# A transformer step on eight cores: x tiles in other places, context values between the queries, second norms on other engines

## The chip, the cores and the metric

The kernel runs on all 8 cores of one Trainium2 chip, without communication between them. Each core has its own share of the tokens and runs the same program. The metric is the device time in microseconds of the slowest core. The engines are TensorE (PE), VectorE (DVE), ScalarE (ACT), GpSimd (POOL) and SyncE (SP, here only a DMA queue). Each runs its own stream of instructions in order; they wait for each other through semaphores.

## The reference

One layer of a hybrid backbone, for context tokens and for latent tokens. For each token x of 1024 channels:

```
x += 0.5 * gate1 * SwiGLU1(mod(rmsnorm(x)))            # feed-forward, 2816 inner channels
h  = mod(rmsnorm(x)); [p | q | k | v | gates] = h @ w_in
A  = PoolMixer(p) @ w_br_pool        # 4 groups, centred mean over 2/4/8/16 positions minus the token
B  = Attn(rms(q), rms(k), v) @ w_br_att   # context: dense over 256 tokens;
                                          # latent: 8x16 neighbourhood + 512 cached context keys
x += gate2 * ((sigmoid(gA) * A + sigmoid(gB) * B) @ w_out)
x += 0.5 * gate3 * SwiGLU2(mod(rmsnorm(x)))
```

mod(h) is h * (1 + scale) + shift with vectors from the conditioning. Normed context keys and context values are outputs too.

## The kernel before

**Tokens.** A core has 1024 context tokens (tiles 0 and 1 of 512), 1024 latent tokens (tiles 2 and 3) and 256 neighbouring latent tokens (tile 4). Channels lie on the 128 partitions: a tile of x is 8 chunks of 128 channels x tokens in f32 (`XT[0..3]`, 16 KB a partition each, and `XH`), and its normed, modulated copy in bf16 is `XN`.

**Scheduling.** `build_program` runs as a Python program that emits instructions into one stream per engine; `Prog.emit` adds the semaphore waits from what is read and written, and `P.claim` hands a stretch of memory to new buffers, whose first writers then wait for all readers and writers of the old ones. What is emitted first on an engine runs first there. Interleaving is done with generators: `weave` and `weave_gen` draw pieces from a side generator in proportion to the declared costs of a main one.

**First feed-forward part** (`ff_phase`). It runs in 11 blocks of 256 inner channels. A block makes a step for each tile and one more: gate and up projections of tile s in two halves (`ff_GU`: 16 matmuls, an ACT silu, a DVE product), and the down projection of tile s-1 (`ff_DN`: 8 chunks of 2 matmuls, each evicted into x by DVE at L430). In the last block `tile_done` spills a finished x tile to memory over the SP queue (`x_spill`) and appends the tile's second norm (`norm_gen`) to a side list, from which `pump` draws two or three pieces between the chunks of the next step.

**A second norm** (`norm_gen`, L620 ff.). Eight squares of the x chunks into `XN`, by ACT and POOL in turn (`sq="pa"`); eight matmuls with a matrix of 1/1024 (`norm_stat`), into a bank of PSUM that the down projection uses too; Ln and Exp on ACT (the reciprocal root); then for each chunk a product with it (`scaled`: DVE, every fourth on POOL, `sc="vvvp"`) into one of two temporaries, and a modulation from there into `XN` (`modulated`: ACT, `mo="a"`; `"av"` alternates ACT and DVE). In the last block the norm of tile s-2 goes with step s. The last pieces of tile 3's norm and all of tile 4's are left for the mixer.

**The mixer** (`mixer`). The context queries (`qk_gen(0, "q")`: 8 groups of 8 matmuls, each with an ACT square, a matmul that sums squares by head, Ln and Exp, and a DVE eviction) are woven with what is left of the norms. Then come context keys and, chained behind them, context values (`v_gen`: 8 groups of 8 matmuls, an ACT copy to f32 that is also written out over SP, a DVE cast), woven with the pooling branch (`p_gen`: 8 groups of 8 matmuls, DVE copies, windows summed by DVE over 1024 tokens, a last DVE difference per channel group, two mixing matmuls and two ACT evictions per group). Then latent queries, keys and values are woven with context attention, and so on. Queries, keys and values are put where x tiles lay: `QT[0]` and `KT[0]` in the place of `oX[2]`, `VB[0]` in `oX[3]`, the latent ones in `oX[0]` and `oX[1]`. Later `x_reload` brings the tiles back.

**Weights** come in units of 256 columns through 8 slots, loaded over the POOL queue (L323) in the order of a plan; a load is emitted when the unit that lies in its slot is released, and stands in POOL's stream between its other work.

```
        def mixer(left):
            while left and left[0][0] <= 2:
                run_all(left.pop(0)[1])
            side = chain_gens(*[g for _t, g in left])
            ...
            weave(qk_gen(0, "q", d1, s1), 16.0, side, 40.0)
            ...
            weave(chain_gens(qk_gen(0, "k", d1, s1), v_gen(0, d1)), 30.0, p_gen(0, d1), 21.0)
```

Of the kernel before, what the change touches and what calls it, by code (L numbers as in the profile page):

```python
# [18 lines left out]
NOWN = NTOK_P + NTOK_S  # L19
# [190 lines left out]
def weave(main, total_main, side, total_side):  # L210
    m = s = 0.0
    alive = True
    for cost in main:
        m += cost
        while alive and s * total_main < m * total_side:
            try:
                s += next(side)
            except StopIteration:
                alive = False
    for _ in side:  # L220
        pass

def weave_gen(main, total_main, side, total_side):
    m = s = 0.0
    alive = True
    for cost in main:
        m += cost
        yield cost
        while alive and s * total_main < m * total_side:
            try:  # L230
                c = next(side)
            except StopIteration:
                alive = False
                break
            s += c
            yield c
    for c in side:
        yield c
# [17 lines left out]
def build_program():  # L256
# [26 lines left out]
    with es:  # L283
        arena_t = es.enter_context(nc.sbuf_tensor("arena", [128, NARENA], F32))
        psum_t = es.enter_context(nc.psum_tensor("ps", [128, 4096], F32))
        P = Prog(nc, es)
# [104 lines left out]
            for mu in range(4):  # L391
                plan(("wo", half, mu), ("wo", mu))

        for nm in ("q", "k", "p", "v"):
            plan_win(0, nm)
        for nm in ("q", "k", "v"):
            plan_win(1, nm)
# [123 lines left out]
        def claim_ff():  # L521
            P.claim(oF, 4096, [("hb", s, j) for s in range(2) for j in range(2)])
            P.claim(oF + 4096, 4096, [("sil", s) for s in range(2)])

        def claim_x(tt):
            off = oX[tt] if tt < 4 else oXH
            P.claim(off, 16384 if tt < 4 else 8192, [("x", c, tt) for c in range(8)])

        for tt in range(5):
# [8 lines left out]

        def xview(c, t0, n):
            if t0 < NOWN:  # L540
                return XT[t0 // 512][:, c, t0 % 512:t0 % 512 + n]
            return XH[:, c, t0 - NOWN:t0 - NOWN + n]

        def rx(c, t0):
# [4 lines left out]

        def load_x_tile(tt, after=None):  # L550
            t0, n, _c = TT_ALL[tt]
            dst = XT[tt] if t0 < NOWN else XH
            src = xin[:, 8 * t0:8 * (t0 + n)].rearrange("p (c t) -> p c t", c=8)
            for c in range(0, 8, 4):
                P.emit("sp", lambda e, c=c: e.dma_start(out=dst[:, c:c + 4, :], in_=src[:, c:c + 4, :]),
                       writes=[rx(cc, t0) for cc in range(c, c + 4)], deps=[after], dma_sem="x%d_%d" % (tt, c))
# [232 lines left out]
            out_toks.append(tok)  # L789

        def x_spill(tt):
            P.emit("sp", lambda e: e.dma_start(out=xs_d[:, tt * 4096:(tt + 1) * 4096],
                                               in_=XT[tt].rearrange("p c t -> p (c t)")),
                   reads=[P.R("x", c, tt) for c in range(8)], writes=[P.R("xs", tt)], dma_sem="xs%d" % tt)

        def x_reload(tt):
            claim_x(tt)
            P.emit("sp", lambda e: e.dma_start(out=XT[tt].rearrange("p c t -> p (c t)"),
                                               in_=xs_d[:, tt * 4096:(tt + 1) * 4096]),
                   reads=[P.R("xs", tt)], writes=[P.R("x", c, tt) for c in range(8)], dma_sem="xr%d" % tt)  # L800

        BASE = (0, 1024)
# [418 lines left out]
        def chain_gens(*gens):  # L1221
            for g in gens:
                for c in g:
                    yield c

        def mixer(left):
            while left and left[0][0] <= 2:
                run_all(left.pop(0)[1])
            side = chain_gens(*[g for _t, g in left])
            P.claim(oYT, 8192, [("yt", g) for g in range(4)])  # L1230
            P.claim(oS, 8192, [("qt", 1, hp, i) for hp in range(4) for i in range(8)])
            P.claim(oX[2], 8192, [("qt", 0, hp, i) for hp in range(4) for i in range(8)])
            P.claim(oX[2] + 8192, 8192, [("kt", 0, hp) for hp in range(4)])
            P.claim(oG, 2048, [("sq", s) for s in range(2)])
            P.claim(oG + 2048, 6144, [("rsq", s) for s in range(3)])
            P.claim(oG + 8192, 8192, [("knf", s) for s in range(4)])
            P.claim(oG + 16384, 8192, [("vst", s) for s in range(4)])
            d1, s1 = PsumPool(P, [0, 1, 2, 3, 4, 5], "d1"), PsumPool(P, [6, 7], "s1")
            weave(qk_gen(0, "q", d1, s1), 16.0, side, 40.0)
            P.claim(oX[3], 8448, [("vb", 0, i) for i in range(8)])  # L1240
            P.claim(oX[1] + 11616, 4096, [("kct",)])
            P.claim(oX[0], 10240, [("kt", 1, hp) for hp in range(4)])
            P.claim(oX[0] + 10240, 4224, [("vc",)])
            P.claim(oX[1], 10560, [("vb", 1, i) for i in range(10)])
            P.claim(oX[1] + 10560, 32, [("rc", s) for s in range(2)])
            P.claim(oX[1] + 10592, 1024, [("on", s) for s in range(2)])
            weave(chain_gens(qk_gen(0, "k", d1, s1), v_gen(0, d1)), 30.0, p_gen(0, d1), 21.0)
            P.emit("pool", lambda e: e.dma_start(out=VC.rearrange("p i h f -> p (i h f)"), in_=cv_d[:, :]),
                   writes=[P.R("vc")], dma_sem="vcl")
            P.emit("pool", lambda e: e.dma_start(out=KCT, in_=ck_d[:, :, :]), writes=[P.R("kct")], dma_sem="kcl")  # L1250
            d2, s2 = PsumPool(P, [4, 5, 6], "d2"), PsumPool(P, [7], "s2")
            weave(chain_gens(qk_gen(1, "q", d2, s2), qk_gen(1, "k", d2, s2), v_gen(1, d2)), 54.0, ctx_att(), 32.0)
            P.claim(oF, 8192, [("sg", s) for s in range(4)])
            d3 = PsumPool(P, [6, 7], "d3")
            kept = []
            weave(weave_gen(merge_gen(0, d3), 64.0, p_gen(1, d3, keep=kept), 23.0), 108.0, lat_att(), 96.0)
            x_reload(0)
            x_reload(1)
            d4 = PsumPool(P, [0, 1, 2, 3, 6, 7], "d4")
            for g, dt, s, _d in kept:  # L1260
                run_all(pool_mix(g, dt, s, d4))
            run_all(merge_gen(1, d4, [0]))
            run_all(wo_gen(0, d4))
            x_reload(2)
            x_reload(3)
            claim_rs()
            weave(merge_gen(1, d4, [1, 2, 3]), 64.0,
                  chain_gens(norm_gen(2, TT_ALL[0], gap=4), norm_gen(2, TT_ALL[1], gap=4)), 52.0)
            wg = wo_gen(1, d4)
            for _ in range(8):  # L1270
                next(wg)
            n3 = norm_gen(2, TT_ALL[2], sc="vvvp", gap=4)
            weave(wg, 14.0, n3, 20.0)
            return [(3, norm_gen(2, TT_ALL[3], sc="vvvp", gap=4))]
# [28 lines left out]
        def ff1_tile_done(ti):  # L1303
            if ti < 4:
                x_spill(ti)
            return norm_gen(1, TT_ALL[ti], sc="vvvp", gap=4)

        left = ff_phase(0, 0, TT_ALL, after_block=ff1_after_block, tile_done=ff1_tile_done,
                        lazy_load=load_x_tile, blk0_hook=ff1_blk0_hook, first_mod=first_mod)
# [176 lines left out]
```

How the kernel before makes its waits and increments, by code:

```python
    def replay(self, eng, engine, final_waits=()):  # L180
        for waits, fn, incspec in self.streams[eng]:
            for s, v in waits:
                engine.wait_ge(self.sems[s], v)
            ins = fn(engine)
            if incspec is not None:
                ins.then_inc(self.sems[incspec[0]], incspec[1])
        for s, v in final_waits:
            engine.wait_ge(self.sems[s], v)
```

## Time and profile before

| | us |
|---|---|
| median of 3 runs | 1688.96 (1688.82 to 1689.36) |
| profiled execution, span of the slowest core (core 3) | 1700.4 |
| profiled execution, span of core 0 / of the fastest core | 1685.8 / 1680.7 |
| PE busy, core 3 | 1536.0 (90%) |
| DVE busy, core 3 | 956.5 (56%) |
| ACT busy, core 3 | 494.2 (29%) |
| POOL busy, core 3 | 158.2 (9%) |

The profiled execution has its span per core as its time; it is a separate execution from the three timed ones, and cores 2 and 3 ran in it at a lower mean clock than the others. Times inside the trace are microseconds from the start of a core's span. In timelines a row gives start, duration, engine, line, operation, output and input with shapes, how many instructions were merged, and in brackets the idle time before it and what ended it. Line 413 is the matmul helper, 422 the ACT helper, 426 DVE's product of two tensors, 430 DVE's scalar-tensor-tensor, 436 DVE's tensor-scalar, 442 DVE's copy or cast, 603 POOL's product of two tensors.

### The profile page before, as it was taken

How to read it: one execution, taken by the hardware profiler on the slowest of the kernel's cores; microseconds unless marked ns; L12 is line 12 of the kernel's file. 1: busy time of each engine (PE TensorE's matmuls, PEld its weight loads, DVE VectorE, ACT ScalarE, POOL GpSimd, SP SyncE). 2: the span in 40 equal slices, each digit the busy share in tenths (PEclk: the TensorE clock that was granted, in tenths of full speed). 3: DMA queues.
4: the chain of work that ended last, by engine and by line, in shares of the span. 5: the costliest groups of instructions: out<-in, count | busy, mean ns of one | idle time of the engine just before them, and what ended most of it. 6: DMA issues, size and time to landing. Idle time of an engine off the chain costs nothing.

```text
span 1700.4 us, 25281 instructions; the slowest of 8 cores (1680.7 to 1700.4 us)
## 1 busy us (share of the span) xinstructions
PE 1536.0 (90%) x8548; PEld 695.4 (41%) x8548; DVE 956.5 (56%) x1646; ACT 494.2 (29%) x739; POOL 158.2 (9%) x235
## 2 busy tenths in 40 slices
PE   1689999999999995698889888999999999999998
PEld 1234444444444442243434444444334444444443
DVE  2256556555566554464546665345366666666666
ACT  2651110111111125745636566235421111111110
POOL 2131000000000012300000000021210000000000
PEclk9799999999999997787889899999999999999999
DMA  9906442345432332457225355584322222222005
GB/s 183 243 1 91 75 67 37 48 74 76 75 48 43 59 87 99 101 116 142 37 56 120 99 113 113 138 186 75 50 38 38 37 38 38 38 38 38 13 1 198
DMA packets 35788, 134.68 MB, mean 79 GB/s; under 512 B 5072, under 2 KB 5200, under 8 KB 33616
## 3 DMA queue, kind: packets, MB, share of 16 engines
q0 software_dynamic: 22560, 79.88, 30.3%
q1 hardware_dynamic: 13104, 53.18, 9.3%
q8 instruction: 73, 1.20, 0.3%
q14 instruction: 51, 0.42, 0.1%
HBM read 191.95 MB, written 20.97 MB: 125 GB/s over the span
## 4 chain that ended last, share of the span: by engine, by line
PE 79%; DVE 6%; issue 5%; ACT 4%; DMA 4%; POOL 1%; DVEq 0%; ACTq 0%; SPq 0%; POOLq 0%
PE ps L413 76%; ACT arena L422 3%; DVE arena L430 3%; PE ps L410 3%; DMA arena<-wts 3%; DVE arena L426 2%; POOL arena L603 1%; DMA arena<-xin 1%; DVE arena L436 1%; ACT L422 1%; DVEq L183 0%; DVE arena L445 0%; DVE arena L442 0%; ACTq L183 0%; POOL arena L323 0%
## 5 line engine op out<-in xcount | busy, mean ns | idle before, releaser
L413 PE MATMUL ps<-arena 128*128 128x512 bf16 (+3 forms) x7108 | 1476.7, 363 | 132.9 <-DVE arena L430 53.5
L413 PEld LDWEIGHTS ps<-arena 128*128 128x128 bf16 x7108 | 646.7, 100 | 919.6 <-issue 336.8
L430 DVE SCALAR_TENSOR_TENSOR arena<-ps,arena 128x512 f32<-128x512 f32 (+2 forms) x860 | 562.5, 714 | 89.6 <-ACT arena L422 47.1
L422 ACT ACTIVATE arena<-ps 128x512 f32<-128x512 f32 (+4 forms) x418 | 266.1, 652 | 1045.8 <-PE ps L413 526.7
L426 DVE TENSOR_TENSOR arena<-arena,ps 128x512 bf16<-128x512 f32 (+1 forms) x198 | 130.2, 658 | 411.7 <-PE ps L413 382.4
L426 DVE TENSOR_TENSOR arena<-arena 128x512 f32<-128x512 f32 (+10 forms) x196 | 141.6, 738 | 114.9 <-ACT arena L422 89.3
L323 POOL DMA_DIRECT2D arena<-wts x150 | 79.9, 536 | 1255.5 <-PE ps L413 1025.0
L422 ACT ACTIVATE arena<-arena 128x512 bf16<-128x512 f32 (+6 forms) x230 | 165.6, 748 | 86.9 <-DVE arena L426 25.0
L410 PE MATMUL ps<-arena 128*128 128x65 bf16 (+3 forms) x1440 | 80.6, 214 | 25.5 <-DVE arena L436 16.0
L603 POOL TENSOR_TENSOR arena<-arena 128x512 bf16<-128x512 f32 (+3 forms) x77 | 75.9, 1010 | 186.4 <-ACT arena L422 99.3
L410 PEld LDWEIGHTS ps<-arena 64*128 64x128 bf16 (+1 forms) x1440 | 53.5, 98 | 79.0 <-issue 69.8
L430 DVE SCALAR_TENSOR_TENSOR arena<-arena,ps 128x512 f32<-128x512 f32 x64 | 43.8, 684 | 51.0 <-PE ps L413 45.3
L436 DVE TENSOR_SCALAR arena<-ps,arena 128x64 bf16<-128x64 f32 (+1 forms) x136 | 38.0, 280 | 18.7 <-PE ps L413 3.6
L422 ACT ACTIVATE arena<-ps,arena 128x512 f32<-128x512 f32 (+2 forms) x66 | 43.5, 664 | 13.5 <-PE ps L413 12.5
L422 ACT ACT_TABLE_LOAD x25 | 32.1, 1283 | 46.2 <-PE ps L413 43.2
L442 DVE CAST arena<-ps 128x128 bf16<-128x128 f32 (+2 forms) x58 | 22.3, 391 | 19.7 <-PE ps L410 11.3
L442 DVE COPY arena<-ps 128x512 f32<-128x512 f32 x16 | 11.0, 687 | 7.1 <-PE ps L413 3.7
L442 DVE CAST arena<-arena 128x512 bf16<-128x512 f32 x16 | 6.8, 425 | 9.1 <-ACT arena L422 8.1
L430 DVE SCALAR_TENSOR_TENSOR arena<-arena 128x1024 bf16<-128x1024 f32 (+1 forms) x14 | 10.8, 770 | 1.0 <-DVE arena L426 0.2
L426 DVE TENSOR_TENSOR arena<-ps,arena 128x6 f32<-128x6 f32 (+2 forms) x20 | 3.3, 165 | 14.1 <-PE ps L413 13.1
L445 DVE RECIPROCAL arena<-ps 128x2 f32<-128x2 f32 (+1 forms) x48 | 8.0, 167 | 0.8 <-PE ps L410 0.8
L438 DVE TENSOR_SCALAR arena<-arena 128x512 bf16<-128x512 f32 x4 | 1.9, 542 | 0.1
(12 smaller groups left out, 6.1 us busy)
## 6 DMA issues: line engine op xcount, KB each, us to landing
arena<-wts POOLq DMA_DIRECT2D x150, 512.0 KB, 8.8
arena<-xin SPq DMA_DIRECT2D x8, 1024.0 KB, 13.6
xspill<-arena SPq DMA_DIRECT2D x4, 2048.0 KB, 7.0
arena<-xspill SPq DMA_DIRECT2D x4, 2048.0 KB, 14.7
yoT<-arena SPq DMA_DIRECT2D x32, 256.0 KB, 2.3
arena<-ebias SPq DMA_DIRECT2D x12, 640.0 KB, 5.1
arena<-ebias SPq DMA_DIRECT2D x8, 768.0 KB, 5.4
nkT<-arena SPq DMA_DIRECT2D x8, 256.0 KB, 2.9
```

What stands on the lines that cost most here:

```text
L323: wtok.append(P.emit("pool", lambda e: e.dma_start(out=WR[:, s, :], in_=src), writes=[wslot_res[s]], dma_sem="w%d" % s))
L410: return P.emit("pe", lambda e: e.matmul(out, lhsT=lhsT, rhs=rhs, start=start, stop=stop, skip_group_check=True), reads=reads, writes=writ ...
L413: return P.emit("pe", lambda e: e.matmul(out, lhsT=lhsT, rhs=rhs, start=start, stop=stop), reads=reads, writes=writes, inc=inc)
L422: return P.emit("act", lambda e: e.activation(out=out, in_=in_, func=func, **kw), reads=reads, writes=writes)
L426: return P.emit("dve", lambda e: e.tensor_tensor(out=out, in0=in0, in1=in1, op=op), reads=reads, writes=writes)
L430: return P.emit("dve", lambda e: e.scalar_tensor_tensor(out=out, in0=in0, scalar=scalar, in1=in1, op0=op0, op1=op1), reads=reads, writes=w ...
L436: return P.emit("dve", lambda e: e.tensor_scalar(out=out, in0=in0, scalar1=s1, scalar2=None, op0=op0), reads=reads, writes=writes)
L438: return P.emit("dve", lambda e: e.tensor_scalar(out=out, in0=in0, scalar1=s1, scalar2=s2, op0=op0, op1=op1), reads=reads, writes=writes)
L442: return P.emit("dve", lambda e: e.tensor_copy(out=out, in_=in_), reads=reads, writes=writes)
L445: return P.emit("dve", lambda e: e.reciprocal(out=out, in_=in_), reads=reads, writes=writes)
L603: return P.emit("pool", lambda e: e.tensor_tensor(out=out, in0=in0, in1=in1, op=op), reads=reads, writes=writes)
```

## The change

Four edits. (1) `xphys` puts tiles 0 and 1 (context) where tiles 2 and 3 (latents) lay and the reverse, until the reload, which uses the old places. (2) Context values are woven with the context queries, in turn, and what is left of the norms is woven with both; context keys are woven with the pooling branch alone. The weight plan follows: q, v, k, p. (3) The second norms take all squares on POOL (`sq="p"`) and modulate on ACT and DVE in turn (`mo="av"`). (4) The loop at the mixer's start runs out norms with tags up to 1.

```diff
-        for nm in ("q", "k", "p", "v"):
+        for nm in ("q", "v", "k", "p"):
             plan_win(0, nm)
...
+        xphys = [2, 3, 0, 1]
+
         def claim_x(tt):
-            off = oX[tt] if tt < 4 else oXH
+            off = oX[xphys[tt]] if tt < 4 else oXH
...
-                return XT[t0 // 512][:, c, t0 % 512:t0 % 512 + n]
+                return XT[xphys[t0 // 512]][:, c, t0 % 512:t0 % 512 + n]
...
-            dst = XT[tt] if t0 < NOWN else XH
+            dst = XT[xphys[tt]] if t0 < NOWN else XH
...
         def x_reload(tt):
+            xphys[tt] = tt
             claim_x(tt)
...
-            while left and left[0][0] <= 2:
+            while left and left[0][0] <= 1:
                 run_all(left.pop(0)[1])
...
-            weave(qk_gen(0, "q", d1, s1), 16.0, side, 40.0)
             P.claim(oX[3], 8448, [("vb", 0, i) for i in range(8)])
+            weave(weave_gen(qk_gen(0, "q", d1, s1), 16.0, v_gen(0, d1), 14.0), 30.0, side, 75.0)
...
-            weave(chain_gens(qk_gen(0, "k", d1, s1), v_gen(0, d1)), 30.0, p_gen(0, d1), 21.0)
+            weave(qk_gen(0, "k", d1, s1), 16.0, p_gen(0, d1), 21.0)
...
-            return norm_gen(1, TT_ALL[ti], sc="vvvp", gap=4)
+            return norm_gen(1, TT_ALL[ti], sq="p", sc="vvvp", mo="av", gap=4)
```

`x_spill` and `x_reload` take the place of the tile once, when they are emitted.

## Rows read from the trace of the kernel before

**Rows 1.** The page's slices, PE busy and granted clock in tenths, 40 slices.
```profile
PE   1689999999999995698889888999999999999998
...
PEclk9799999999999997787889899999999999999999
```

**Rows 2.** The list of cores: span and mean granted clock.
```profile
core 0: 1685.8 us, clock 0.963
...
core 3: 1700.4 us, clock 0.947
```

**Rows 3.** Stretches of core 0: PE, PEld, DVE, ACT, POOL busy, clock, DMA.
```profile
692.30:721.40 29.10, 20.68 (x80) 8.43 (x81) 11.99 (x20) 24.32 (x44) 8.97 (x13) 0.87 0.45 73
721.40:776.50 55.10, 48.80 (x211) 21.22 (x213) 37.50 (x59) 26.01 (x43) 3.33 (x7) 0.94 0.51 120
```

**Rows 4.** Timeline of ACT, core 0: silus, Ln, square of keys, value copy.
```profile
617.47 0.60 ACT L422 ACTIVATE arena<-ps 128x512 f32<-128x512 f32 x1 [4.58 <-PE ps L413]
622.65 0.60 ACT L422 ACTIVATE arena<-ps 128x512 f32<-128x512 f32 x1 [4.58 <-PE ps L413]
...
653.07 0.60 ACT L422 ACTIVATE arena<-ps 128x512 f32<-128x512 f32 x1 [5.86 <-PE ps L413]
...
673.82 0.38 ACT L422 ACTIVATE arena<-ps 128x256 f32<-128x256 f32 x1 [4.30 <-PE ps L413]
...
690.80 0.69 ACT L422 ACTIVATE arena<-ps,arena 128x512 f32<-128x512 f32 x1 [2.42 <-PE ps L413]
...
723.14 0.58 ACT L422 ACTIVATE arena<-ps 128x512 bf16<-128x512 f32 x1
...
774.95 0.60 ACT L422 ACTIVATE arena<-ps 128x512 f32<-128x512 f32 x1 [2.48 <-PE ps L413]
```

**Rows 5.** Stretches of core 0, PE alone: busy, granted clock, DMA share, GB/s.
```profile
646.80:652.20 5.40, 5.39 (x14) 0.52 0.14 49
652.20:655.50 3.30, 2.45 (x11) 1.00 0.00 0
```

**Rows 6.** Timeline of PE, core 0: the statistic, queries, and the last mixing.
```profile
646.81 7.89 PE L413 MATMUL ps<-arena 128*128 128x512 bf16 x23 [3.97 <-DVE arena L430]
...
699.49 0.74 PE L413 MATMUL ps<-arena 128*128 128x512 bf16 x2 [3.50 <-ACT arena L422]
...
716.24 3.85 PE L413 MATMUL ps<-arena 128*128 128x512 bf16 x10 [3.23 <-ACT arena L422]
...
770.32 6.29 PE L413 MATMUL ps<-arena 128*128 128x512 bf16 x18 [4.94 <-DVE arena L430]
```

**Rows 7.** Timeline of POOL, core 0: s7 with squares, and what follows tile 3.
```profile
641.06 5.26 POOL L603 TENSOR_TENSOR arena<-arena 128x512 f32<-128x512 f32 x5 [3.10 <-DVE arena L430]
...
698.89 1.27 POOL L603 TENSOR_TENSOR arena<-arena 128x512 f32<-128x512 f32 x1 [2.82 <-ACT arena L422]
700.10 1.66 POOL L323 DMA_DIRECT2D arena<-wts x3
701.75 2.33 POOL L603 TENSOR_TENSOR arena<-arena 128x256 bf16<-128x256 f32 x4
```

**Rows 8.** The page's groups: VectorE's modulation as the first norm has it.
```profile
L438 DVE TENSOR_SCALAR arena<-arena 128x512 bf16<-128x512 f32 x4 | 1.9, 542 | 0.1
```

**Rows 9.** Timeline of DVE, core 0: first products of tiles 0 to 3.
```profile
633.69 0.69 DVE L426 TENSOR_TENSOR arena<-arena 128x512 f32<-128x512 f32 x1 [0.98 <-ACT arena L422]
...
637.36 1.15 DVE L426 TENSOR_TENSOR arena<-arena 128x512 f32<-128x512 f32 x1 [0.45 <-ACT arena L422]
...
656.49 0.69 DVE L426 TENSOR_TENSOR arena<-arena 128x512 f32<-128x512 f32 x1 [1.00 <-ACT arena L422]
...
677.03 0.69 DVE L426 TENSOR_TENSOR arena<-arena 128x512 f32<-128x512 f32 x1 [1.90 <-ACT arena L422]
...
692.31 1.29 DVE L426 TENSOR_TENSOR arena<-arena 128x512 f32<-128x512 f32 x2 [0.59 <-ACT arena L422]
```

**Rows 10.** Groups of DVE, core 0, from 721.4 to 771: busy, mean ns.
```profile
L442 DVE CAST arena<-arena 128x512 bf16<-128x512 f32 x15 | 6.3, 426 | 2.4 <-ACT arena L422 1.5
...
L430 DVE SCALAR_TENSOR_TENSOR arena<-arena 128x1024 bf16<-128x1024 f32 x4 | 4.9, 1220 | 0.4 <-DVE arena L426 0.2
```

More of the change, by code:

```diff
@@ L791, in x_spill @@
         def x_spill(tt):
-            P.emit("sp", lambda e: e.dma_start(out=xs_d[:, tt * 4096:(tt + 1) * 4096],
-                                               in_=XT[tt].rearrange("p c t -> p (c t)")),
+            src = XT[xphys[tt]].rearrange("p c t -> p (c t)")
+            P.emit("sp", lambda e: e.dma_start(out=xs_d[:, tt * 4096:(tt + 1) * 4096], in_=src),
                    reads=[P.R("x", c, tt) for c in range(8)], writes=[P.R("xs", tt)], dma_sem="xs%d" % tt)
         def x_reload(tt):
+            xphys[tt] = tt
             claim_x(tt)
-            P.emit("sp", lambda e: e.dma_start(out=XT[tt].rearrange("p c t -> p (c t)"),
-                                               in_=xs_d[:, tt * 4096:(tt + 1) * 4096]),
+            dst = XT[tt].rearrange("p c t -> p (c t)")
+            P.emit("sp", lambda e: e.dma_start(out=dst, in_=xs_d[:, tt * 4096:(tt + 1) * 4096]),
                    reads=[P.R("xs", tt)], writes=[P.R("x", c, tt) for c in range(8)], dma_sem="xr%d" % tt)
```

## The prediction

> **What bounds the kernel now.** I read the page's slices first [rows 1]: TensorE (PE) is at 9 tenths nearly everywhere, and the dent lies in slices 15 to 18, where the granted clock falls too. Then the list of cores [rows 2]: core 3, which the page shows, runs at a lower mean clock than core 0, so I take all durations from core 0 (1685.8 us); the median of the timed runs, 1688.96 us, is 3.2 us above that, and I add the sum of my terms to this median. The stretches of core 0 [rows 3] say what fills the dent: while the queries are projected, ACT is busy 24.3 of 29.1 us and PE 20.7; while keys, values and pooling run, PE is busy 48.8 of 55.1 us and DVE 37.5. Last the engines' own timelines, since all four run their streams strictly in order of emission: who is late is read from who stands behind whom.
>
> A full-clock matmul of 512 columns costs 0.216 us: silu to silu 5.18 us, 24 matmuls apart [rows 4]. After a wait of some microseconds PE works at the lower clock level, 1.2 GHz (0.52 granted from 646.8 to 652.2), and is back at 2.4 GHz behind that [rows 5]: 0.43 us a matmul for 5.4 us, a loss of about 2.7 us for each long wait.
>
> In the last block of the first feed-forward part, each step hides one second norm, and PE stops once in each at that norm's statistic. Today, at 646.81, it waits for VectorE's first eviction of the step [rows 6], which stands behind ACT's modulations and a table load. GpSimd's (Pool's) four squares of that tile end at about the same time: 641.06+5.26 = 646.32 [rows 7]. So two chains run level; the change shortens one and lengthens the other.
>
> **Part 1: all eight squares on Pool, half the modulations on VectorE.** s0 to s7 are the eight scaled products, m0 to m7 the modulations; s3 and s7 are Pool's; with two temporaries each s(c) waits for m(c-2). ACT loses four squares and four modulations a tile; VectorE gains four modulations of 0.54 us [rows 8]; Pool gains four squares of 1.0 us (1.27 for s7 and four squares fill the 5.26 us [rows 7]). Pool's squares of a tile stand behind s7 of the tile before. I lay out one step from its s0 in VectorE's order, with 0.61 to 0.66 for each product or eviction: s0, eviction 4, s1, s2, m1 end at +3.0; Pool's s3 runs to +4.3; eviction 5 and s4 (1.15 us beside Pool's product [rows 9]) to +4.8; m3, s5, s6, eviction 6, m5 to +7.8; s7 to +9.1; eight squares to +17.1. Today s7 ends at +8.6 (633.69 to 642.33). The last statistic matmul then ends at +17.6, at the lower clock, since PE got one matmul per microsecond before it.
> - Tile 1: from s0 at 633.69 the statistic is done at 651.3, eight gate matmuls at 0.43 follow, silu at 654.9 against 653.07 [rows 4]: +1.8 us.
> - Tile 2 (gate on 256 columns, 1.7 us): silu at +19.4 against 673.82-656.49 = 17.3 [rows 4, 9]: +2.1 us.
> - Tile 3: Ln at +17.7 against 690.80-677.03 = 13.8 [rows 4, 9]: +3.9 us.
>
> Together +7.8 us, with ACT's earlier silus hidden under Pool. Ends: +5 if the statistic drips in without a lower clock behind it, +9 if the train starts half a microsecond later in each step; below nothing only if the squares were not last, which is the rival below. Tile 0's squares stand behind nothing and cost nothing: Pool idles there today.
>
> Here the Trainium skill ("SBUF — State Buffer", section on its two separate sides) speaks against the change: GpSimd and VectorE share a port pair that one instruction holds for its whole length, against a VectorE operation with two SBUF inputs or in a two-port mode. The row agrees: a product took 1.15 us beside Pool's, 0.69 alone [rows 9]. By that rule two or three of the value casts (0.43 us [rows 10]) would hold up Pool's last squares, an estimate of +0.9 us on the sum; without it nothing is added.
>
> **Part 2: values between the queries.** Before, from tile 3's s0 (692.31) to the first key matmul (the square at 723.14 less 0.1 and 8 matmuls) take 29.0 us [rows 4, 9]; eight value groups of 8 matmuls are 13.8 us of PE elsewhere; together 42.8. After: ACT needs about 1.9 us for a query group and 0.6 for a value copy, against 3.6 us of PE, so PE no longer waits for ACT (today 3.50 and 3.23 us [rows 6]). But PE's next statistic, tile 4's, stands after q0, v0, q1. Pool reaches its squares after s7 (ends +8.5 by the order of part 1) and three weight-DMA issues (1.66 us [rows 7]), at +10.1; eight squares of 0.58 [rows 7] end at +14.8. PE is there at +7.3 and stops for 7.5 us. Then 13 groups of 1.73, seven sums of squares (1.5) and 2.7 for the clock: 41.7 us. Gain 1.1 us. Ends: -11.3 with no stop (and no clock loss), +3 if ACT is late for q0 as well. The moved values issue eight output DMAs on SP's queue ahead of the keys'; nothing on the path waits for these. k1, p0 and p1 become the three weight units that load behind s7; their issues stand 30 us ahead of use.
>
> **Part 3: keys with pooling alone.** Values were the cover under which VectorE did the pooling. Keys, pooling and mixing are 31 us of PE (16 groups of 1.73, eight sums, eight mixing matmuls). VectorE's 37.50 us in this stretch [rows 3], less eight value casts (3.4) and two query evictions (1.5), leave 32.6 of busy time; by order it starts at 3.5, waits 3.7 for the first key's reciprocal root, and works 33 us up to the last pooling difference (1.22 us [rows 10]), which ends at 40.5, or 43 where PE must wait for a bank. I take 41.5. The last mixing matmuls wait for it (today's 4.94 us, 770.32 [rows 6]); with 0.6 for them and 2.7 for the clock, 44.8 us. Before: 721.3 to the last value copy at 774.95 [rows 4], less 13.8: 39.8. Loss 5.1 us; ends 0 and +7.
>
> **Part 4: the rest.** Swapped places: the memory under the first queries and values then belonged to tiles 0 and 1, whose spill is long done; no query eviction waits for a place today (the first one waits for ACT's chain), so nothing goes; nor is anything added at the reload, which is back at the old places. Ends: -1 and +1. The loop that runs out norms with tags up to 2, now 1, finds only tags 3 and 4: step 5 pulls 24 of tile 3's 26 pieces, in both kernels. Nothing.
>
> Sum: 7.8 - 1.1 + 5.1 + 0 = +11.8 us; **1688.96 + 11.8 = 1700.8 us.**
>
> **Rivals.**
> - ACT's relief decides (faster). Mechanism: at the statistic the first eviction, not Pool, is last. For: ACT is the busiest engine from 692 to 721 [rows 3]. Then each of three steps comes 1.3 us earlier (eviction at +11.8 instead of +13.1), -4; part 2 gives -11.3, part 3 stays +5.1: 1678.8 us. Against: squares would have to end by +11.8 instead of +17.1, under 0.35 us each; they take 1.0 [rows 7].
> - The clock does not fall where matmuls drip in or wait: tile 1 and tile 2 lose 2.6 us less, parts 2 and 3 each 2.7: 1692.8 us. For: PE is not wholly idle there. Against: 0.52 after today's shorter wait [rows 5].
> - Worse: the bank waits in part 3 lower the clock twice more (+4), ACT is late for q0 (+2): 1707 us. For: the keys' banks are held until VectorE comes.
>
> **How the numbers follow.** The forecast 0.56, ACT's relief 0.17, the clock 0.13, worse 0.14. About 0.2% (3.4 us) is what a measurement can tell from no change. Faster takes all of the relief, 0.17; same 0.10 of the clock case; slower the rest, 0.73. The range 1686 to 1710 leaves out the relief and little else.
>
> **What would show it.** Right: Pool with runs of eight squares, each behind a 1.27 us product; a matmul about every microsecond before the tiles' statistics; a PE stop of 6 to 9 us some 7 us after tile 3's s0; VectorE nearly solid from the first keys to the last pooling difference, with a PE wait for it of over 5 us. Wrong: statistics that still start some 13 us after s0, or PE solid from the first query to the first key; then the time falls below 1689.

## The result, and the profile after

The changed kernel is slower, by about as much as forecast: median 1702.38 us against 1689.76 for the kernel before on the same chip, ratio 1.0067, 95% interval [1.0044, 1.0089]. The forecast was 1700.8 us.

The page's slices and the list of cores answer to [rows 1, 2]: the dent in slices 15 to 18 is deeper (5, 5, 9, 6 tenths on PE where the kernel before had 5, 6, 9, 8), and the slowest core has a span of 1699.3 us. Rows of after in this section are those of core 7, which its page shows. In them L605 is Pool's tensor-tensor line (L603 in the kernel before), L438 VectorE's modulations, L426 its products, L430 its evictions and differences.

```profile
PE   1689999999999995596889898999999999999998
...
POOL 2131000000000025400000000021210000000000
PEclk9689999999999997699999999999999999999999
```
```profile
core 0: 1694.1 us, clock 0.957
...
core 7: 1699.3 us, clock 0.954
```

Stretches of after, with the columns of [rows 3]: the last block's steps, queries with values, and keys with pooling.

```profile
634.00:702.00 68.00, 38.66 (x141) 14.47 (x139) 38.84 (x60) 20.76 (x26) 32.06 (x30) 0.71 0.22 93
702.00:743.60 41.60, 34.76 (x145) 14.47 (x144) 19.05 (x37) 22.95 (x41) 11.31 (x17) 0.86 0.43 95
743.60:792.50 48.90, 35.74 (x154) 14.87 (x154) 34.80 (x51) 21.43 (x35) 4.23 (x8) 0.93 0.51 104
```

In the first of them no engine is busy for 60% of the time, which is how a chain of dependent work looks in a profile. The timelines name its links. Pool (answers to [rows 7]): every run of nine is s7 and the next tile's eight squares.

```profile
...
642.06 9.43 POOL L605 TENSOR_TENSOR arena<-arena 128x512 f32<-128x512 f32 x9 [3.66 <-DVE arena L438]
...
690.39 9.42 POOL L605 TENSOR_TENSOR arena<-arena 128x512 f32<-128x512 f32 x9 [3.66 <-DVE arena L438]
...
709.92 1.26 POOL L605 TENSOR_TENSOR arena<-arena 128x512 f32<-128x512 f32 x1 [3.40 <-DVE arena L438]
711.12 1.68 POOL L323 DMA_DIRECT2D arena<-wts  x3
712.82 4.60 POOL L605 TENSOR_TENSOR arena<-arena 128x256 bf16<-128x256 f32 x8
```

PE (answers to [rows 6]): the first step's statistic, of which five matmuls go at once and three wait for Pool, one a microsecond, then the train; the stop at tile 4's statistic; the matmuls that wait for VectorE during keys and pooling, the last for 5.65 us.

```profile
646.66 2.39 PE L413 MATMUL ps<-arena 128*128 128x512 bf16 x5 [0.24 <-DVE arena L430]
649.63 0.38 PE L413 MATMUL ps<-arena 128*128 128x512 bf16 x1 [0.58 <-POOL arena L605]
650.63 0.38 PE L413 MATMUL ps<-arena 128*128 128x512 bf16 x1 [0.62 <-POOL arena L605]
651.63 5.52 PE L413 MATMUL ps<-arena 128*128 128x512 bf16 x17 [0.62 <-POOL arena L605]
...
708.77 0.38 PE L413 MATMUL ps<-arena 128*128 128x512 bf16 x1 [0.94 <-DVE arena L426]
713.59 0.37 PE L413 MATMUL ps<-arena 128*128 128x256 bf16 x1 [4.45 <-POOL arena L605]
...
717.56 40.70 PE L413 MATMUL ps<-arena 128*128 128x256 bf16 x180 [0.20 <-POOL arena L605]
...
773.55 4.26 PE L413 MATMUL ps<-arena 128*128 128x512 bf16 x19 [2.34 <-DVE arena L430]
...
787.97 4.56 PE L413 MATMUL ps<-arena 128*128 128x512 bf16 x11 [5.65 <-DVE arena L430]
```

ACT (answers to [rows 4]): the first step's silu, Ln of tile 3, the first square of keys, the square of the seventh key group, the first of the latent queries.

```profile
655.24 0.60 ACT L422 ACTIVATE arena<-ps 128x512 f32<-128x512 f32 x1 [11.57 <-PE ps L413]
...
700.63 0.69 ACT L422 ACTIVATE arena<-ps,arena 128x512 f32<-128x512 f32 x1 [10.54 <-PE ps L413]
...
745.41 0.60 ACT L422 ACTIVATE arena<-ps 128x512 bf16<-128x512 f32 x1
...
777.26 0.60 ACT L422 ACTIVATE arena<-ps 128x512 bf16<-128x512 f32 x1 [6.00 <-PE ps L413]
...
792.63 1.51 ACT L422 ACTIVATE arena<-ps 128x512 bf16<-128x512 f32 x2 [1.21 <-PE ps L413]
```

VectorE (answers to [rows 9, 10]): s0 of tiles 0, 1, 2 and 3; between them m7 (643.43), which waits for s7 and has eviction 7 behind it; then the sixth key's eviction, the last pooling difference.

```profile
633.91 0.69 DVE L426 TENSOR_TENSOR arena<-arena 128x512 f32<-128x512 f32 x1 [1.03 <-ACT arena L422]
...
643.43 1.17 DVE L438 TENSOR_SCALAR arena<-arena 128x512 bf16<-128x512 f32 x1 [1.51 <-POOL arena L605]
644.52 0.74 DVE L430 SCALAR_TENSOR_TENSOR arena<-ps,arena 128x512 f32<-128x512 f32 x1
...
658.94 0.69 DVE L426 TENSOR_TENSOR arena<-arena 128x512 f32<-128x512 f32 x1 [1.00 <-ACT arena L422]
...
682.25 0.69 DVE L426 TENSOR_TENSOR arena<-arena 128x512 f32<-128x512 f32 x1 [1.58 <-ACT arena L422]
...
702.15 1.29 DVE L426 TENSOR_TENSOR arena<-arena 128x512 f32<-128x512 f32 x2 [0.59 <-ACT arena L422]
...
779.33 0.75 DVE L430 SCALAR_TENSOR_TENSOR arena<-ps,arena 128x512 f32<-128x512 f32 x1 [2.67 <-ACT arena L422]
...
786.60 1.23 DVE L430 SCALAR_TENSOR_TENSOR arena<-arena 128x1024 bf16<-128x1024 f32 x1
```

From these rows I cut three phases, and read them in every kernel of this study. **Tail**: tile 0's s0 to tile 3's s0, three steps. **Q**: from there to the first square of keys on ACT. **KP**: from there to the first square of latent queries. Where nothing in them was changed, the tail repeats within 0.1 us from kernel to kernel and KP within 0.6 (53.0 to 54.0, against 53.57), so they tell edits apart where timed ratios have wide intervals. Nearly all cores of a kernel agree in each phase within 0.2 us. Core 0 of every kernel, in us:

| kernel | tail | Q | KP | sum, against before | ratio of times, 95% interval |
|---|---|---|---|---|---|
| before | 58.62 | 30.83 | 53.57 | 0 | 1 |
| after | 68.22 | 43.30 | 47.23 | +15.7 | 1.0067 [1.0044, 1.0089] |
| norms_only | 68.21 | 34.05 | 53.97 | +13.2 | 1.0108 [1.0063, 1.0153] |
| values_places | 58.69 | 40.98 | 47.67 | +4.3 | 1.0019 [1.0010, 1.0029] |
| places_only | 58.70 | 30.87 | 53.55 | +0.1 | 0.9999 [0.9990, 1.0008] |
| no_swap | 68.25 | 43.3 | 47.2 | +15.7 | 1.0053 [1.0022, 1.0084] |
| modulate_only | 61.05 | 31.97 | 53.7 | +3.7 | 1.0007 [0.9978, 1.0036] |
| pool_squares | 62.81 | 34.30 | 53.0 | +7.1 | 1.0026 [0.9994, 1.0057] |
| squares_shared | 61.13 | 41.05 | 49.2 | +8.4 | 1.0044 [1.0029, 1.0059] |
| split_values | 58.61 | 38.95 | 55.11 | +9.7 | 1.0016 [0.9990, 1.0042] |
| changed_products_dve | 65.69 | 38.85 | 47.5 | +9.0 | 1.0036 [1.0023, 1.0049] |
| pool_copies_act | 68.25 | 43.26 | 49.73 | +18.2 | 1.0092 [1.0075, 1.0108] |
| products_dve | 59.49 | 33.68 | 53.8 | +4.0 | 1.0017 [1.0008, 1.0026] |
| products_copies | 59.46 | 33.7 | 56.1 | +6.2 | 1.0036 [1.0022, 1.0049] |

In some executions of norms_only, and of the kernel before and the four others timed with it on one chip (no_swap, modulate_only, pool_squares, split_values), two cores ran 12 to 18 us longer at a lower clock, which blurs these ratios; the median span of the eight cores moves there by +9.7 (norms_only), +13.9 (no_swap), +4.3 (modulate_only), +7.3 (pool_squares) and +11.0 us (split_values), nearer to the sums.

### The profile page after: what moved, and what is told of

Its sections match the earlier page's. It is cut to its first block, busy times and chain, and to the rows that moved or that the text cites. A ratio compares the mean times of both kernels' runs of the same rounds, so it can differ in the third digit from the quotient of the medians.

```text
span 1699.3 us, 25271 instructions; the slowest of 8 cores (1694.0 to 1699.3 us)
## 1 busy us (share of the span) xinstructions
PE 1519.8 (89%) x8548; PEld 690.6 (41%) x8548; DVE 969.0 (57%) x1666; ACT 470.1 (28%) x699; POOL 177.0 (10%) x255
## 4 chain that ended last, share of the span: by engine, by line
PE 76%; DVE 7%; issue 5%; DMA 5%; ACT 3%; POOL 3%; DVEq 0%; ACTq 0%; SPq 0%; POOLq 0%
PE ps L413 74%; DVE arena L430 4%; DMA arena<-wts 3%; PE ps L410 3%; ACT arena L422 3%; POOL arena L605 3%; DVE arena L426 2%; DMA arena<-xin 1%; DMA arena<-ebias 1%; DVE arena L436 1%; ACT L422 1%; DVE arena L438 0%; DVE arena L442 0%; DVEq L183 0%; POOL arena L323 0%
## 5 line engine op out<-in xcount | busy, mean ns | idle before, releaser
L413 PE MATMUL ps<-arena 128*128 128x512 bf16 (+3 forms) x7108 | 1461.1, 360 | 147.2 <-DVE arena L430 64.8
L430 DVE SCALAR_TENSOR_TENSOR arena<-ps,arena 128x512 f32<-128x512 f32 (+2 forms) x860 | 562.9, 715 | 81.0 <-ACT arena L422 40.8
L426 DVE TENSOR_TENSOR arena<-arena,ps 128x512 bf16<-128x512 f32 (+1 forms) x198 | 130.3, 658 | 408.8 <-PE ps L413 393.9
L426 DVE TENSOR_TENSOR arena<-arena 128x512 f32<-128x512 f32 (+10 forms) x196 | 143.0, 746 | 111.3 <-ACT arena L422 84.5
L422 ACT ACTIVATE arena<-arena 128x512 bf16<-128x512 f32 (+6 forms) x190 | 142.0, 765 | 94.2 <-DVE arena L426 38.1
L605 POOL TENSOR_TENSOR arena<-arena 128x512 bf16<-128x512 f32 (+3 forms) x97 | 94.6, 1002 | 180.0 <-DVE arena L438 63.3
L430 DVE SCALAR_TENSOR_TENSOR arena<-arena,ps 128x512 f32<-128x512 f32 x64 | 43.8, 685 | 50.9 <-PE ps L413 45.2
L422 ACT ACT_TABLE_LOAD x25 | 32.1, 1283 | 46.4 <-PE ps L413 43.5
L438 DVE TENSOR_SCALAR arena<-arena 128x512 bf16<-128x512 f32 (+1 forms) x24 | 14.2, 601 | 7.1 <-POOL arena L605 7.0
L430 DVE SCALAR_TENSOR_TENSOR arena<-arena 128x1024 bf16<-128x1024 f32 (+1 forms) x14 | 10.8, 770 | 1.0
L426 DVE TENSOR_TENSOR arena<-ps,arena 128x6 f32<-128x6 f32 (+2 forms) x20 | 3.3, 166 | 13.8 <-PE ps L413 12.7
```

Of the source, the lines that this page charges most:

```text
L413: return P.emit("pe", lambda e: e.matmul(out, lhsT=lhsT, rhs=rhs, start=start, stop=stop), reads=reads, writes=writes, inc=inc)
L422: return P.emit("act", lambda e: e.activation(out=out, in_=in_, func=func, **kw), reads=reads, writes=writes)
L426: return P.emit("dve", lambda e: e.tensor_tensor(out=out, in0=in0, in1=in1, op=op), reads=reads, writes=writes)
L430: return P.emit("dve", lambda e: e.scalar_tensor_tensor(out=out, in0=in0, scalar=scalar, in1=in1, op0=op0, op1=op1), reads=reads, writes=w ...
L438: return P.emit("dve", lambda e: e.tensor_scalar(out=out, in0=in0, scalar1=s1, scalar2=s2, op0=op0, op1=op1), reads=reads, writes=writes)
L605: return P.emit("pool", lambda e: e.tensor_tensor(out=out, in0=in0, in1=in1, op=op), reads=reads, writes=writes)
```

## The experiments

**Which edit costs what.** Theory: the norms' edit (3) and the order of values (2) cost, each in its own phase; the places (1) and the loop (4) nothing. norms_only is the kernel before with edit 3 alone; values_places is after with the norms of before:

```diff
-            return norm_gen(1, TT_ALL[ti], sc="vvvp", gap=4)
+            return norm_gen(1, TT_ALL[ti], sq="p", sc="vvvp", mo="av", gap=4)   # norms_only, from before
...
-            return norm_gen(1, TT_ALL[ti], sq="p", sc="vvvp", mo="av", gap=4)
+            return norm_gen(1, TT_ALL[ti], sc="vvvp", gap=4)                    # values_places, from after
```

> The kernel before with edit 3 alone (all squares of the second norms on GpSimd, modulations on ScalarE and VectorE in turn). Theory (GpSimd's runs of eight squares, in order behind s7 of the tile before, make the statistic late): the last block of the feed-forward part is longer by about the 9.6 us seen in the trace of the changed kernel (68.2 us from tile 0's first product to tile 3's, against 58.6 before); tile 4's statistic waits for GpSimd as well, but PE was waiting for ScalarE there, so the queries end -3 to +1 us against before; time about 1689.5 + 6 to +11, 1698. Rival (the loss is only VectorE without the values as its cover; the norm edit relieves ScalarE): not above 1690.

> Edits 1, 2 and 4 without edit 3: swapped places, values between the queries, keys with pooling alone; norms as before. Theory: the last block is as before (58 to 59 us from first product to first product); from tile 3's s0 to the first key 37 to 41 us instead of 41.5 in the changed kernel and 29.0+13.8 before; keys with pooling 7 us longer than before less the values, as in the changed kernel; sum between -2 and +4 against before, about 1691. Rival (the values are the whole loss): 1698 or more.

Measured: with norms_only the whole +9.6 of the tail is there, and Q is 3.2 longer, where -3 to +1 was expected: PE waits for Pool at tile 4's statistic there too, though no values stand in Q (2.19 us at 707.23, then single matmuls up to 711.18). With values_places the tail is untouched; 13.8 us of values came into Q, which grew by 10.2, and left KP, which shrank by 5.9 only: +4.3, a little above the +4 that was the most expected. Both edits cost, each where its work stands.

places_only has edits 1 and 4 alone on the kernel before; no_swap takes the exchange of places out of after:

```diff
+        xphys = [2, 3, 0, 1]
...
-            while left and left[0][0] <= 2:
+            while left and left[0][0] <= 1:      # places_only: these, and the uses of xphys
...
-        xphys = [2, 3, 0, 1]
+        xphys = [0, 1, 2, 3]                     # no_swap, from after
```

> Edit 1 (and 4) alone: the x tiles change places, everything else as before. Theory: nothing waits for a place here, time within 1 us of before. Rival (the places of the tiles decide when the first queries can be written): 3 us or more faster than before.

> The changed kernel with the x tiles left at their old places, so that the first values are written where tile 3 lay. Theory: tile 3 is spilled and its last product done when the first value is written, so nothing is added: within 1.5 us of the changed kernel, 1701 to 1704. Rival (the swap is what lets values run between the queries): 5 us or more slower than the changed kernel.

Measured: every phase of places_only within 0.1 us of before, ratio 0.9999; no_swap's phases are those of after. The places neither cost nor buy anything, alone or under the new order.

**Inside the norms' edit.** modulate_only is before with `mo="av"`, pool_squares is before with `sq="p"`, squares_shared is after with the squares on Pool and ACT in turn:

```diff
-            return norm_gen(1, TT_ALL[ti], sc="vvvp", gap=4)
+            return norm_gen(1, TT_ALL[ti], sc="vvvp", mo="av", gap=4)           # modulate_only
+            return norm_gen(1, TT_ALL[ti], sq="p", sc="vvvp", gap=4)            # pool_squares
...
-            return norm_gen(1, TT_ALL[ti], sq="p", sc="vvvp", mo="av", gap=4)
+            return norm_gen(1, TT_ALL[ti], sq="pa", sc="vvvp", mo="av", gap=4)  # squares_shared
```

> The changed kernel with one word changed: squares on GpSimd and ScalarE in turn, modulations still on ScalarE and VectorE in turn. Theory: GpSimd's run is four squares, ends at s0 + 13.4 instead of +17.4; tile 1's and tile 2's silus come 2 to 3 us earlier than before and 4 to 5 us earlier than in the changed kernel, tile 3's Ln at about +14; the last block is 53 to 56 us from first to last first product; the stop at tile 4's statistic shrinks from 5 to about 3 us; time 1683 to 1692, middle 1687. Rival (squares do not decide, the modulations on VectorE or the values do): 1698 or more.

> The kernel before with the modulations of the second norms on ScalarE and VectorE in turn, squares as before, nothing moved. In the run with shared squares the last block took 61.1 us from tile 0's first product to tile 3's (58.6 before, 68.2 changed): VectorE's m7 waits there for GpSimd's s7 and holds the evictions behind it. Theory (that is the modulations' own price): 61 us here too, the queries end 1 to 2 us sooner since ScalarE has less to do, sum +1 to +3 against before, about 1691. Rival (the 2.5 us belong to the values or the places): 58.6 us in the last block, time at or below before.

> The kernel before with all squares of the second norms on GpSimd, modulations on ScalarE as before, nothing moved. Theory (GpSimd's run of eight squares alone makes the statistic late): s7 ends at s0 + 8.6, the run at +16.7, the last block takes 65 to 68 us, and tile 4's statistic stops PE among the queries, +2 to +3; time 1697 to 1701. Rival (the run is late only because VectorE's modulations hold s7 and the evictions): not over 62 us in the last block, time below 1693.

squares_shared missed: 1697.67 us where 1683 to 1692 was expected. With half the squares back on ACT the tail is still 2.5 longer than before, and KP is 2.0 longer than after's, mostly by PE's clock: behind the same wait of 2.34 us 19 matmuls take 5.95 us at a granted clock of 0.71 (764.93), against 4.26 us at 1.00 in after (core 0, 769.27). modulate_only, the same norm on the kernel before, has the same 61.05. So the modulations alone cost 2.4, and the squares alone 4.2 (pool_squares), between theory (+6 to +9) and rival. Q missed in both: +1.1 in modulate_only, where 1 to 2 us less was expected, and +3.5 in pool_squares, where +2 to +3 was; modulate_only's time, 1695.5, was expected at about 1691. The steps, s0 to s0, tell more than the sum:

| against before, us | step 1 | step 2 | step 3 |
|---|---|---|---|
| modulate_only | -1.9 | +1.0 | +3.3 |
| pool_squares | +0.2 | +0.6 | +3.4 |
| after | +2.2 | +2.8 | +4.6 |

Step 1 has some relief of ACT, and more of the clock. The silu of the tile before stands behind four modulations instead of eight, and comes 1.7 us earlier after s0 (642.15 is s0+9.2, against 644.54, s0+10.9). PE's statistic starts only 0.4 us earlier (s0+12.75 against s0+13.1), since evictions now stand behind m7 on VectorE. The other 1.5 us are PE's clock: before, it is granted 0.50 up to s0+18.3, behind 3.97 us of standing still; in modulate_only, where two matmuls stand in that wait, it is granted 1.00 from s0+15.0 on. That these two raised it is not shown. The same distance from s0, PE alone, core 0, of modulate_only and of before:

```profile
648.00:649.00 1.00, 1.00 (x7) 1.00 0.80 279
```
```profile
651.00:652.00 1.00, 1.00 (x4) 0.50 0.00 0
```

In step 3 the evictions decide. VectorE and PE of modulate_only, core 0, tile 2's norm (s0 at 675.43):

```profile
684.95 1.17 DVE L438 TENSOR_SCALAR arena<-arena 128x512 bf16<-128x512 f32 x1 [1.52 <-POOL arena L603]
686.04 2.70 DVE L430 SCALAR_TENSOR_TENSOR arena<-ps,arena 128x512 f32<-128x512 f32 x6
...
688.89 6.36 PE L413 MATMUL ps<-arena 128*128 128x512 bf16 x24 [0.95 <-DVE arena L430]
```

m7 waits 1.52 us for s7 on Pool and then takes 1.17 us beside Pool's first square (0.54 alone [rows 8]); six evictions stand behind it, s0+10.6 where the kernel before has its row of evictions at s0+6.6 (683.62 - 677.03), and PE's statistic stands behind these. In pool_squares it is Pool that PE waits for: its train ends 16.4 us after s0 (630.08).

```profile
637.22 9.24 POOL L603 TENSOR_TENSOR arena<-arena 128x512 f32<-128x512 f32 x9 [2.82 <-ACT arena L422]
...
646.62 4.67 PE L413 MATMUL ps<-arena 128*128 128x512 bf16 x17 [0.41 <-POOL arena L603]
```

In after s7 waits for m5 on VectorE and ends 9.4 us after s0 (642.06 + 1.26 - 633.91; the rest of the 9.43 are squares) against 8.6 before, so the squares end at s0+17.6. That is 1.2 us a step, 3.6 in three, of the 5.4 by which after's tail exceeds that of pool_squares. The silu comes 3.75 us behind the last square in step 1 and 2.54 in step 2, against 3.20 and 1.49 in pool_squares, 1.6 us in the two: about the rest.

**Values in halves.** split_values keeps the norms of before, puts four value groups between the queries and leaves four behind the keys, as a cover for pooling:

```diff
+            vg = v_gen(0, d1)
+            weave(weave_gen(qk_gen(0, "q", d1, s1), 16.0, (next(vg) for _ in range(4)), 7.0), 23.0, side, 40.0)
...
+            weave(chain_gens(qk_gen(0, "k", d1, s1), vg), 23.0, p_gen(0, d1), 21.0)
```

> Norms as in the kernel before, places swapped, but only the first four value groups between the queries and the other four behind the keys, woven with the pooling; the rest of the norms is drawn at the old rate. Theory: four groups (6.9 us of PE) fill the time in which ScalarE holds up the queries, from tile 3's s0 to the first key's square 31 to 34 us (30.8 before), and four groups keep VectorE's cover, first key's square to first latent query's 44 to 47 us (53.6 before); sum 76 to 80 against 84.4, time 1681 to 1686. Rival (the queries' time is set by PE's statistic of tile 4, so values add in full; and pooling is bound by VectorE whatever runs beside it): 38 and 47 us, no gain, 1689 or more.

Missed: 6.9 us of values in Q lengthen it by 8.1, and the 6.9 left in KP lengthen it by 7.4 over values_places. PE, core 0:

```profile
721.95 6.81 PE L413 MATMUL ps<-arena 128*128 128x512 bf16 x18 [4.14 <-ACT arena L422]
...
779.90 6.84 PE L413 MATMUL ps<-arena 128*128 128x512 bf16 x18 [7.16 <-DVE arena L430]
```

The last mixing starts 48.2 us after the first square of keys (779.90 - 731.74). With no values beside pooling it is 42.7 (values_places, 777.03 - 734.31), with all eight 47.2 ([rows 4, 6], 770.32 - 723.14). So the first four groups of values stretch pooling's chain as much as eight, and the wait for VectorE at its end stays, 7.16 us. A part is PE's clock: 20 matmuls at 755.45 take 5.87 us at a granted 0.76. What the second four add is covered; what the first four add is not. Why four delay the chain as much as eight was not tried: the order in which their pieces are drawn differs too.

**Looking for a version that keeps the gain.** changed_products_dve takes the scaled products from Pool in after, so that its squares stand behind nothing; pool_copies_act gives ACT pooling's copies; products_dve takes the products from Pool in the kernel before, and products_copies does both there.

```diff
-            return norm_gen(1, TT_ALL[ti], sq="p", sc="vvvp", mo="av", gap=4)
+            return norm_gen(1, TT_ALL[ti], sq="p", mo="av", gap=4)      # changed_products_dve, from after
...
-                        vcopy(pp[:, 2 * ti:2 * ti + 2, 8:264], bank_ap(b).rearrange("p (s l) -> p s l", s=2),
-                              [banks[b]], [rp])
+                        actv(pp[:, 2 * ti:2 * ti + 2, 8:264], bank_ap(b).rearrange("p (s l) -> p s l", s=2),
+                              AF.Copy, [banks[b]], [rp])                # pool_copies_act, from after
...
-            return norm_gen(1, TT_ALL[ti], sc="vvvp", gap=4)
+            return norm_gen(1, TT_ALL[ti], gap=4)                       # products_dve, products_copies, from before
```

> The changed kernel with all scaled products of the second norms on VectorE: the eight squares stay on GpSimd, but no s3 and s7 stand in front of them there. Theory (the squares are late because they queue behind s7 of the tile before): each square starts when its chunk is evicted, the statistic waits for an eviction again; the last block 54 to 60 us from tile 0's first product to tile 3's instead of 68.2, the stop at tile 4's statistic nearly gone, first key's square 35 to 39 us behind tile 3's s0 instead of 43.3; time 1683 to 1691. Rival (eight squares at 1.0 us are too slow for GpSimd whatever stands before them): 66 us or more in the last block, 1698 or more.

> The changed kernel with the eight evictions of the pooling projection on ScalarE instead of VectorE (5 us of VectorE's work out of the stretch of keys and pooling). Theory (VectorE bounds that stretch since the values left it): first key's square to first latent query's 42 to 43.5 us instead of 47.2, time 4 to 5 us under the changed kernel, about 1698. Rival (the stretch is set by the chain of the last group alone, or by PE's banks): 46 us or more, no change against the changed kernel.

> The kernel before with all scaled products of the second norms on VectorE, nothing else. Theory (GpSimd's two products of 1.27 us stand in the chain from Exp to the next silu, twice 0.8 us of ScalarE's waiting): m7 ends 2 us earlier after s0, the last block 52 to 56 us instead of 58.6, time 1682 to 1687. Rival (VectorE is as late as GpSimd was: evictions and port): 58 us or more, no gain.

> The same as the run before this, and the eight evictions of the pooling projection on ScalarE. Theory: last block 52 to 56 us; keys, pooling and values 50 to 52 us instead of 53.6, since the pooling's last difference comes sooner; time 1679 to 1685, faster than before and changed. Rival (with values as cover VectorE's load does not count): 53.5 us, time as in the run before.

changed_products_dve: 1695.07 us, better than after. Q fell to 38.85 as expected. Pool no longer stops PE at tile 4's statistic, but PE waits there for ACT, 4.32 us at 709.25. The tail missed: 65.69 where 54 to 60 was expected. Pool's train of nine is gone too: the first four squares of a tile still run together, behind four evictions, and each of the second four stands alone, behind the eviction of its chunk, beside VectorE's work. Timelines of Pool and VectorE, core 0:

```profile
635.44 1.35 POOL L605 TENSOR_TENSOR arena<-arena 128x512 bf16<-128x512 f32 x1 [5.30 <-DVE arena L430]
```
```profile
635.21 2.12 DVE L426 TENSOR_TENSOR arena<-arena 128x512 f32<-128x512 f32 x2
...
639.77 1.27 DVE L438 TENSOR_SCALAR arena<-arena 128x512 bf16<-128x512 f32 x1
...
645.63 0.75 DVE L430 SCALAR_TENSOR_TENSOR arena<-ps,arena 128x512 f32<-128x512 f32 x1
```

Two products take 2.12 us beside Pool's square and 1.28 alone, and eviction 7, at 645.63, comes 11.7 us after s0 (633.94); in after, behind m7, it is 10.6 (644.52 - 633.91). VectorE, with two more products a tile, has become the last engine of the step.

pool_copies_act missed the other way: KP 49.73 instead of 42 to 43.5. ACT, core 0, waits with the copies of each next group for VectorE's last difference of the group before, which still reads the buffer; the keys' Ln and Exp stand behind the copies in ACT's order, and VectorE then waits for these.

```profile
757.53 1.08 ACT L422 ACTIVATE arena<-ps 128x512 f32<-128x512 f32 x2 [4.67 <-DVE arena L430]
...
766.90 1.08 ACT L422 ACTIVATE arena<-ps 128x512 f32<-128x512 f32 x2 [3.36 <-DVE arena L430]
```

products_dve and products_copies missed as well: 52 to 56 us of tail expected, 59.5 measured, and KP 56.1 with the copies on ACT. Why the tail did not gain is not shown; the first eviction of the next step comes only 0.3 us earlier after s0 (s0+11.9 against 12.2), and step 3 is 0.9 longer. No version beat the kernel before.

## Why the prediction was right

- **Part 1**, +7.8 forecast, +9.6 measured (steps of 25.0, 23.3, 19.9 us against 22.8, 20.5, 15.3: +2.2, +2.8, +4.6). The mechanism is the one laid out: squares end at s0+17.6 (forecast 17.1), matmuls come one a microsecond, silu at s0+21.3 (forecast 21.2). The end of +9 was named for a train that comes half a microsecond later in each step, and so it did. Two things were laid out otherwise. The clock was to be low for the statistic's last matmuls; they are granted full clock (0.38 us at 649.63 and 650.63), and it falls behind them, to 0.50. And all was put down to Pool's squares: the modulations carry a part through s7 (it ends at s0+9.4; 9.1 was forecast, 8.6 measured before), and alone they cost 2.4 by another path, m7 and the evictions behind it, which the layout lacked, since it stopped at m5. In after the statistic's end waits for Pool behind that.
- **Part 2**, -1.1 forecast. In the same accounting Q with its values went from 30.83 + 13.8 = 44.6 to 43.3: -1.3. PE stopped from 709.15 to 717.56, 8.4 us with seven single matmuls in it, 7.0 us after tile 3's s0; forecast 7.5 us at +7.3. The end of -11.3, no stop, was not reached without one either: Q is 38.85 in changed_products_dve, -5.8 by the same accounting, with a stop that is ACT's and no longer Pool's.
- **Part 3**, +5.1 forecast, +7.4 measured (53.57 - 13.8 = 39.8 to 47.2). This is the mis-sized term. (By its own figures, 44.8 less 39.8, it would be 5.0.) The first key matmul stands at 743.6 (745.41 less 1.83), and the last mixing starts 44.4 us later, where 41.5 was taken and 43 named as the end for bank waits. The rows show these waits: PE waits 2.34 us at 773.55 for VectorE's eviction, so the seventh key's square comes at 777.26 after 6.00 us without work for ACT, and VectorE itself stands still for 2.67 us before 779.33. VectorE is waiting for what it held up.
- **Part 4**, nothing: shown by places_only and no_swap.
- **The sum.** The terms measure 9.6 - 1.3 + 7.4 = 15.7 us, 3.9 more than forecast, and the time rose by 12.6 only. About 3 us come back later, and the forecast had not asked for it. They come back behind two stops of PE in the latent tokens' attention. Stretches of 5 us at the same distance from the first latent query (145 to 155 us), core 0, of before and then of after, with the columns of [rows 3]:

```profile
921.71:926.71 5.00, 1.14 (x28) 1.00 (x29) 4.01 (x12) 2.23 (x3) 0.00 (x0) 0.84 0.17 31
926.71:931.71 5.00, 4.78 (x23) 1.82 (x22) 2.53 (x7) 0.38 (x1) 0.00 (x0) 0.50 0.00 0
```
```profile
933.36:938.36 5.00, 1.56 (x34) 0.97 (x32) 4.47 (x12) 2.54 (x3) 0.00 (x0) 0.97 0.48 79
938.36:943.36 5.00, 4.86 (x33) 2.13 (x33) 2.71 (x9) 0.38 (x1) 0.00 (x0) 0.69 0.00 0
```

PE stops in both, but behind the stop it is granted 0.50 before and 0.69 after, and does 33 matmuls in place of 23. From the first latent query to the end core 0 takes 909.1 us before and 905.7 after; in all, six cores of before take 908.7 to 909.4 (the other two 916) and the eight of after 905.7 to 907.5. ACT's operations, matched in order on core 0, place it: after's lie 0.7 us behind before's ahead of this stop and 0.9 behind it, 1.6 ahead at a second stop (behind it PE is granted 0.57 before and 0.78 after, 180 to 190 us from the first latent query), 2.6 ahead at 220 us. So the clock carries a part; why it returns earlier stays open. norms_only has a short rest too (904.7), but modulate_only a long one (909.5) with a clock between the two. Of places_only, with 0.50 behind the first stop on all its cores, three cores have 905.6 to 905.8 and five 908.1 to 909.2. So a short rest does not follow from one edit, nor from this clock alone. That 1700.8 forecast came so near to 1702.4 measured is to that extent luck: two errors of 3 to 4 us cancelled.
- **The rivals.** ACT's relief did not decide: in modulate_only one step of three is 1.9 us shorter, most of it by the clock, and the three together are 2.4 longer. The clock did fall, to 0.50 behind the matmuls that come one at a time. "Worse" was right that the banks' waits cost something in part 3, in part only.

Of the four signs named ahead, three are in the rows: runs of nine on Pool, a matmul a microsecond, a stop of 8.4 us (6 to 9). The fourth is there in part: PE waits for VectorE for 5.65 us (over 5), but VectorE, which was to be nearly solid, waits 2.95 us before 752.59 and 2.67 us before 779.33, and is busy for 34.80 us of 48.90. A sign named for being wrong, a statistic that still starts 12 to 13 us after s0, is in the rows as well: it starts at s0+12.75 (646.66), behind an eviction. It did not refute the mechanism, since its last three matmuls wait for Pool, and its end decides.

## What to carry to other kernels

Before moving work to an idle engine, write out both engines' streams in order for one step and look at what the moved work stands behind: eight squares cost nothing by Pool's busy time of 9% and, by their place behind s7, 4.2 us in the tail and 3.5 among the queries. Look as well at what then stands behind the moved work: a modulation that waits for Pool holds up an eviction that waits for nothing. Work that covers another engine's chain can be moved only at the price of that chain: KP without its 13.8 us of values, where nothing else in it was moved, was 4.4 to 6.4 us shorter, and no more.

## What the runs showed of the hardware

- An operation of VectorE with one tensor input was held up beside Pool, too: m7 took 1.17 us against 0.54. The Trainium skill ("SBUF — State Buffer", section on its two separate sides) lets the shared pair be taken against a VectorE operation with two SBUF inputs or in a two-port mode. The trace agrees if this one runs in such a mode, which no row shows. The value casts, for which the prediction worked out 0.9 us by that rule, were not tested in after: none of them stands beside Pool's squares there (the nearest, 0.50 us at 712.18, ended before the first, at 712.82). Where one did, it paid: a cast of 0.43 us alone took 1.49 us in values_places, and 1.80 in split_values. Core 0 of values_places:

```profile
702.78 2.53 POOL L605 TENSOR_TENSOR arena<-arena 128x256 bf16<-128x256 f32 x4
703.36 1.49 DVE L442 CAST arena<-arena 128x512 bf16<-128x512 f32 x1 [3.71 <-ACT arena L422]
```

- The clock behind a train of single matmuls was not the same in like cases. The silu of the first step came 19.6 us after s0 in pool_squares and 21.3 us in after, though the squares ended only 1.2 us earlier. Stretches of PE, core 0, of pool_squares and of after, with busy time and granted clock:

```profile
645.00:647.00 2.00, 1.58 (x5) 0.50 0.00 0
...
649.00:651.00 2.00, 2.00 (x11) 1.00 0.00 0
```
```profile
649.00:651.00 2.00, 2.00 (x6) 0.50 0.00 0
651.00:653.00 2.00, 1.85 (x8) 0.92 0.00 0
```

In pool_squares (s0 at 630.08) the statistic's last matmuls run at the lower level, 0.50 or 1.2 GHz, and behind them PE is back at 2.4 GHz by s0+19. In after (s0 at 629.61 on core 0, silu at 650.91) PE is granted 1.00 while they come (645 to 647), falls to 0.50 behind them, and is back only by s0+22. Why is not shown.
